# Sparse attention: queries transposed by DMA, first scores and maxima half a head further ahead; one weight block split in four

**Profile.** How to read it: one execution, slowest core, us unless ns; L and a number is a source line. 1 busy time by engine, 2 the same in 40 slices (tenths; PEclk the granted TensorE clock), 3 DMA queues, 4 the chain that set the end, 5 groups by cost and what they waited for, 6 DMA issues and landing times.

```text
span 853.6 us, 16381 instructions
## 1 busy us (share of the span) xinstructions
PE 827.9 (97%) x5785; PEld 686.6 (80%) x5785; DVE 552.8 (65%) x1544; ACT 493.1 (58%) x1183; POOL 484.2 (57%) x628
## 2 busy tenths in 40 slices
PE   6999998999999997999999999999999999999998
PEld 6999998888888885788888887778887677777786
DVE  4899988887887788461111113476789688888521
ACT  5446658887887886531334223444344889988620
POOL 2000315878887876344446343565674799999641
PEclk9999999899999999999999999999999999999999
DMA  6423232646456545242247222123312100100011
GB/s 220 134 88 96 80 115 82 132 118 117 94 126 118 124 83 130 69 141 78 74 119 156 94 65 82 51 99 105 98 51 99 50 2 3 51 2 3 2 50 49
DMA packets 100763, 73.60 MB, mean 86 GB/s; under 512 B 70197, under 2 KB 83786, under 8 KB 100682
## 3 DMA queue, kind: packets, MB, share of 16 engines
q1 hardware_dynamic: 100640, 72.55, 31.6%
q10 hardware_dynamic: 42, 0.01, 0.0%
HBM read 55.63 MB, written 2.10 MB: 68 GB/s over the span
## 4 chain that ended last, share of the span: by engine, by line
PE 79%; DVE 9%; ACT 5%; issue 3%; DMA 2%; SPq 1%; POOL 1%; ACTq 0%; DVEq 0%; POOLq 0%
PE bank L97 18%; PE bank L99 18%; PE bank L98 18%; PE bank L1286 3%; DVE w_lo L2198 2%; PE bank L510 2%; PE bank L492 2%; PE bank L519 2%; PE bank L511 2%; PE bank L1269 1%; DMA qkT<-k 1%; PE bank L599 1%; ACT prob L1678 1%; PE bank L600 1%; PE bank L598 1%
## 5 line engine op out<-in xcount | busy, mean ns | idle before, releaser
L2018 POOL TENSOR_TENSOR w_lo<-w_raw,w_hi 128x2048 fp32r<-128x2048 f32 (+1 forms) x26 | 118.4, 4554 | 124.2 <-ACT w_hi L1741 124.1
L97 PE MATMUL bank<-w_hi,h_hi 128*128 128x512 f32 (+3 forms) x472 | 171.4, 363 | 2.0 <-DVE h_lo L2118 1.0
L99 PE MATMUL bank<-w_hi,h_lo 128*128 128x512 f32 (+3 forms) x472 | 166.8, 353 | 0.0
L98 PE MATMUL bank<-w_lo,h_hi 128*128 128x512 f32 (+3 forms) x472 | 166.8, 353 | 0.0
L1741 ACT ACTIVATE w_hi<-w_raw 128x2048 fp32r<-128x2048 f32 (+1 forms) x26 | 49.2, 1892 | 94.0 <-PE bank L99 94.0
L97 PEld LDWEIGHTS bank<-w_hi,h_hi 128*128 128x128 f32 x472 | 88.8, 188 | 15.3 <-issue 3.7
L99 PEld LDWEIGHTS bank<-w_hi,h_lo 128*128 128x128 f32 x472 | 88.7, 188 | 11.5
L98 PEld LDWEIGHTS bank<-w_lo,h_hi 128*128 128x128 f32 x472 | 88.9, 188 | 10.1
L797 POOL TENSOR_TENSOR p<-kvr,p 128x512 f16<-128x512 f32 (+1 forms) x96 | 88.5, 942 | 10.3 <-ACT p L713 9.9
L97 PE MATMUL bank<-w_hi,c_hi 128*128 128x256 f32 (+1 forms) x224 | 78.6, 351 | 0.3 <-DVE w_lo L2277 0.2
L97 PE MATMUL bank<-w_hi,o_hi 128*128 128x512 f32 x192 | 77.7, 405 | 0.4 <-DVE o_lo L2354 0.4
(11 more groups left out here) (362 smaller groups left out, 2336.7 us busy)
## 6 DMA issues: line engine op xcount, KB each, us to landing
w_raw<-in_nsa_w_in SPq DMA_DIRECT2D x10, 1024.0 KB, 5.0
w_raw<-in_mla_w_in SPq DMA_DIRECT2D x8, 1024.0 KB, 5.1
w_raw<-in_mla_w_out SPq DMA_DIRECT2D x8, 1024.0 KB, 5.1
w_raw<-in_nsa_w_in SPq DMA_DIRECT2D x8, 984.0 KB, 5.0
w_raw<-in_nsa_w_out SPq DMA_DIRECT2D x4, 1024.0 KB, 5.1
w_raw<-in_mla_w_uq SPq DMA_DIRECT2D x7, 576.0 KB, 4.5
w_raw<-in_mla_w_ukv SPq DMA_DIRECT2D x15, 256.0 KB, 2.9
w_raw<-in_mla_w_in SPq DMA_DIRECT2D x4, 704.0 KB, 5.7
```

Of the source, the lines that this page charges most:

```text
L97: nc.tensor.matmul(out, a[0], b[0], start=start, stop=False)
L98: nc.tensor.matmul(out, a[0], b[1], start=False, stop=False)
L99: return nc.tensor.matmul(out, a[1], b[0], start=False, stop=stop)
L2018: nc.gpsimd.tensor_tensor(w_lo[g % 2][:, :, 0:width], w_raw[g % 2][:, :, 0:width], w_hi[g % 2][:, :, 0:width].bitcast(F32), ALU.subtract). ...
```

**Old kernel.**

| what | value |
|---|---|
| time, median of 3 | 854.2 us |
| profiled execution: time, span | 855.4 us, 853.6 us |
| granted TensorE clock, mean | 0.994 of full speed |
| TensorE busy in the span | 827.9 us (97%), 5785 multiplications |
| VectorE, ScalarE, GpSimd busy | 552.8, 493.1, 484.2 us |
| share of the last chain: TensorE, VectorE, ScalarE, DMA | 79%, 9%, 5%, 2% |
| exponential of the compressed scores, first and last head | starts at 671.4 and 800.1 us |
| first block of the output weights: ScalarE, then GpSimd | 1.9 us from 330.3, 4.5 us from 332.3 |
| TensorE idle before the first small term of the sparse attention | 0.46 us, at 666.34 |
| two multiplications of the compressed scores, start to start | 0.03 us (733.33 to 733.36) |
| DMA transpose of four key blocks in latent attention | 2.5 us to landing (median of 64) |

**Computes.**

```python
q = rope(rms_norm(q.reshape(B, S, NSA_HEADS, DK), g_q), pos, NSA_ROT)
s_c = einsum('btghd,bngd->bghtn', qc, k_cmp) * scale      # 31 compressed keys
o_c = einsum('bghtn,bngd->btghd', masked_softmax(s_c, ...), v_cmp)
s_s = einsum('btghd,bgtkd->bghtk', qc, k_g) * scale       # selected keys
o_s = einsum('bghtk,bgtkd->btghd', masked_softmax(s_s, ...), v_g)
s_w = einsum('btghd,bkgd->bghtk', qc, kb) * scale         # keys of the window
o_w = einsum('bghtk,bkgd->btghd', masked_softmax(s_w, ...), vb)
o = (gc[..., 0:1] * o_c + gc[..., 1:2] * o_s + gc[..., 2:3] * o_w) * silu(z)
x = x + o @ w_out
```

**Change tried.** Queries: ScalarE now copies a head of the normed queries, from SBUF, to fp16 (three buffers), VectorE subtracts to get the low part, and one transposing DMA, issued by SyncE, turns both parts into the query tile (four buffers, padded to 128 columns a block). Heads 0 and 1 are made during the input projection. The transposes on TensorE are gone. The first scores of head n + 1 begin in the second half of head n - 1; the maxima of head n + 1 are turned, and its compressed scores made, in the middle of head n. The three terms of the compressed scores are summed in PSUM, by three multiplications a block of queries instead of two, so VectorE reads them in one operation instead of two. Some of the PSUM banks change places. The first block of the latent layer's output weights is split in four parts, over four steps. The diff, cut to its core:

```diff
@@ -410,8 +410,12 @@
                         return p[n % 2][:, at:at + wide_of(u)].rearrange("p (c d) -> p c d", c=2)
-                    qT_hi = [at_slab(f"qT_hi{a}", 20 + 4 * a, [DK + 2, SEQ], F16) for a in range(2)]
-                    qT_lo = [at_slab(f"qT_lo{a}", 22 + 4 * a, [DK, SEQ], F16) for a in range(2)]
+                    QR, QS = 4, 3
+                    qT = [at_slab(f"qT{a}", 112 + 2 * a, [P, 2, SEQ], F16) for a in range(QR)]
+                    qT_hi = lambda n: qT[n % QR][0:DK + 2, 0, :]
+                    qT_lo = lambda n: qT[n % QR][0:DK, 1, :]
+                    q16 = [at_slab(f"q16_{a}", 128 + 2 * a, [P, 2, NT, P], F16) for a in range(QS)]
+                    q_head = lambda n: qs[:, :, n * DK:(n + 1) * DK]
                     o_sw = at_slab("o_sw", 28, [P, NT, 2, DV])
@@ -428,13 +432,13 @@
-                    score_bank, x_bank = bank[2:5], bank[7]
+                    score_bank, x_bank = [bank[2], bank[4], bank[3]], bank[7]
                     first_bank = lambda k: bank[k % 2 if k >= U else 4 + k % 2]
...
                     o_last = bank[6][:, 0:2 * DV1].rearrange("p (b d) -> p b d", b=2)
-                    max_bank = lambda n: bank[0] if n else bank[6]
-                    ct_at, cv_at = x_bank[:, 0:P], bank[6][:, 2 * P - NT:2 * P + NT * DV]
-                    q_turned, q_hi, q_lo, rows_set = sem("q_turned1"), sem("q_hi1"), sem("q_lo1"), sem("rows_set1")
+                    max_bank = lambda n: bank[1] if n else bank[6]
+                    ct_at, cv_at = x_bank[:, P:2 * P], bank[6][:, 2 * P - NT:2 * P + NT * DV]
+                    q_hi, q_lo, q_landed, rows_set = (sem(n) for n in ("q_hi1", "q_lo1", "q_landed1", "rows_set1"))
                     f_done, max_done, m_turned, m_in = sem("f_done1"), sem("max_done1"), sem("m_turned1"), sem("m_in1")
@@ -445,13 +449,28 @@
                     turn_bank = bank[0:2]
-                    out_bank = lambda c, t: bank[(2, 3, 4, 7, 5, 6, 0, 1)[NT * c + t]]
+                    out_bank = lambda c, t: bank[(2, 4, 3, 7, 5, 6, 0, 1)[NT * c + t]]
                     o1_turned, o1_hi_made, o1_lo_made = sem("o1_turned"), sem("o1_hi_made"), sem("o1_lo_made")
...
+                    def turn_q(sp, n):
+                        if n == 0:
+                            sp.wait_ge(rows_set, 2)
+                        sp.wait_ge(q_lo, n + 1)
+                        if n:
+                            sp.wait_ge(q_landed, 16 * n)
+                        if n >= QR:
+                            sp.wait_ge(s_done, U * (n - QR + 1))
+                        sp.dma_start_transpose(qT[n % QR][:, :, :].rearrange("d s (t c) -> d (s t) c", t=NT),
+                                               q16[n % QS][:, :, :, :].rearrange("p s t d -> p (s t d)")
+                                               ).then_inc(q_landed, 16)
                     def sync(sp):
+                        for n in range(2, H):
+                            turn_q(sp, n)
                         rows = nsa_w_out[0].rearrange("(k p) c -> p k c", p=P)
@@ -465,32 +484,25 @@
                     def tensor(pe):
-                        def turn_q(n):
-                            if n:
-                                pe.wait_ge(c_left, n)
-                            else:
+                        def first_scores(n, u):
+                            k = U * n + u
+                            i, branches = tile_of[u]
+                            tok, keys = slice(i * P, (i + 1) * P), (i + 1) * P
+                            if n == 0 and u == 0:
                                 pe.wait_ge(kt_hi, 2 * G + 1)
                                 pe.wait_ge(kt_lo, 2 * G + 1)
-                            if n % HPG == 0:
-                                pe.wait_ge(normed1, KCMP + 1 + NT * (n // HPG + 1))
-                            for t in range(NT):
-                                last = nc.tensor.transpose(x_bank[0:DK, t * P:(t + 1) * P],
-                                                           qs[:, t, n * DK:(n + 1) * DK], ident[:, :])
-                            last.then_inc(q_turned, 1)
-                        def first_scores(n, u):
-                            a, k = n % 2, U * n + u
-                            i, branches = tile_of[u]
-                            tok, keys = slice(i * P, (i + 1) * P), (i + 1) * P
                             if u == 0:
-                                pe.wait_ge(q_hi, n + 1)
+                                pe.wait_ge(q_landed, 16 * (n + 1))
                             if k >= 2:
                                 pe.wait_ge(max_done, k - 1)
+                            if n >= 2 and u == 1:
+                                pe.wait_ge(m_in, n)
+                            if n == 1 and u < 2:
+                                pe.wait_ge(n_left, NT * (NIN - 1) + u + 1)
                             b0, nb = branches[0], len(branches)
                             nc.tensor.matmul(first_bank(k)[:, 0:nb * keys].rearrange("p (b c) -> p b c", b=nb),
-                                             qT_hi[a][0:DK, tok], kT_hi[0:DK, b0:b0 + nb, n // HPG, 0:keys],
+                                             qT_hi(n)[0:DK, tok], kT_hi[0:DK, b0:b0 + nb, n // HPG, 0:keys],
                                              start=True, stop=True).then_inc(f_done, 1)
...
@@ -550,23 +561,18 @@
                                 mask(n, u)
-                                if u == 0 and n + 1 < H:
-                                    turn_q(n + 1)
                         def compressed_scores(n):
-                            a = n % 2
-                            pe.wait_ge(q_lo, n + 1)
                             for i in range(NT):
                                 tok = slice(i * P, (i + 1) * P)
-                                dst = x_bank[:, i * 2 * NC:(i + 1) * 2 * NC]
-                                nc.tensor.matmul(dst, qT_hi[a][0:DK, tok], kcT[:, :, n // HPG, :], start=True, stop=False)
-                                last = nc.tensor.matmul(dst[:, 0:NC], qT_lo[a][:, tok], kcT[:, 0, n // HPG, :],
-                                                        start=False, stop=True)
+                                dst = x_bank[:, i * NC:(i + 1) * NC]
+                                nc.tensor.matmul(dst, qT_hi(n)[0:DK, tok], kcT[:, 0, n // HPG, :], start=True, stop=False)
+                                nc.tensor.matmul(dst, qT_hi(n)[0:DK, tok], kcT[:, 1, n // HPG, :], start=False, stop=False)
+                                last = nc.tensor.matmul(dst, qT_lo(n)[:, tok], kcT[:, 0, n // HPG, :], start=False, stop=True)
                             last.then_inc(c_done, 1)
...
                             pe.wait_ge(c_exp, n + 1)
-                            pe.wait_ge(q_lo, min(n + 2, H))
                             nc.tensor.transpose(ct_at, c_e[:, :, :].rearrange("p i n -> p (i n)"),
...
@@ -646,26 +652,38 @@
+                        HALF_U = U // 2
                         def ahead(u):
...
                             first_scores(0, u + 1)
+                            if u + 2 == U:
+                                compressed_scores(0)
+                        def beside_last(k):
+                            if k == KP - 1:
+                                turn_max(0)
+                            elif k:
+                                first_scores(1, k - 1)
...
                             for n in range(H):
-                                more = n + 1 < H
-                                def beside(u):
-                                    if more:
-                                        first_scores(n + 1, u)
-                                    else:
-                                        turn_o(u)
-                                compressed_scores(n)
-                                turn_max(n)
+                                def beside(j):
+                                    ahead_n, u = n + 1 + (j + HALF_U) // U, (j + HALF_U) % U
+                                    if n + 1 == H:
+                                        turn_o(j)
+                                    elif ahead_n < H:
+                                        first_scores(ahead_n, u)
                                 start_scores(n)
+                                if n == 0:
+                                    first_scores(1, 2)
+                                    pe.wait_ge(r1_made, HALF_GATE)
                                 scores(n, 2)
@@ -680,25 +698,31 @@
                                 beside(2)
-                                beside(3)
                                 scores(n, 5)
                                 mask(n, 5)
+                                beside(3)
                                 turn_compressed(n)
+                                if n + 1 < H:
+                                    turn_max(n + 1)
+                                if n:
+                                    values(n - 1, 3)
+                                pe.wait_ge(ct_ready, n + 1)
```

(160 more changed lines are left out.)

**Predicted.** It took TensorE to stream almost without a gap in the sparse attention, with GpSimd's little idle as the limit on gains. From 854.2 us it took 9 us gross and gave back 4 for GpSimd: 849.2 us, range 844.0 to 854.5.

**Effect.** Slower: a run takes 1.6% more time than it did.

The changed kernel took 867.9 us (median of 4 runs, 866.3 to 868.8), beside 854.25 us before: the ratio is 1.0161, with a 95% interval of 1.0149 to 1.0174. It is 13.6 us slower. The profiled execution took 866.3 us, with a span of 864.5 us.

A forecast was written before the change was run, and what follows sets the result against it.

The forecast's parts named there:

- the turn of the maxima mid-head: Sparse attention: turning maxima mid-head removes most of TensorE's 4.6 us load wait for the row of maxima, say 3 us.
- Net 0.3 us a head: Sparse attention, TensorE: transposes leaving save 0.43 us a head, four more multiplications cost 0.12; 4.5 us over 15 heads.
- 4 us are lost to it: Sparse attention: GpSimd, busy 39.28 and 37.06 of 40 us, limits how far heads close up; 4 of 9 us lost.
- The rival that the prediction named: VectorE's two-SBUF-input subtraction slows GpSimd 0.8 us a head, its idle is used up: 857 us; chance of slower 0.10.
- The stage's start gains about 1 us: Start of the sparse attention stage: 0.46 us of idle and the turn ahead of it go, about 1 us.
- The weight block in four parts gains 0.5 us: Output weights' first block: splitting shortens the 2.9 us wait behind a softmax row by perhaps 0.5 us.
- The transposing DMA is hidden: Query transfer: the DMA, 2.5 us for half as much in the table, has over a head's time before its first reader.

**Why the prediction was wrong.**

The prediction was 849.2 us, faster, within 844.0 to 854.5; measured were 867.9 us against 854.25 before. The main cause is the new order of the sparse attention. With the order of before put back and all else of the change kept, the kernel took 861.3 us, 1.0067 of the time before instead of 1.0161, so the order alone costs 8.0 us. The forecast gave the order a gain of 3 us, and put nothing for what it does to VectorE's queue.

- **TensorE has small stalls, and the turn of the maxima mid-head takes 3 us of them away.** The wait for the row of maxima before the large terms did vanish (4.6 us of its loads' idle), but there was nothing to gain from it: in the kernel before, such a load waited 0.29 us and its multiplication still started 0.22 us after the one before it, like the multiplications ahead of it. And the step left out a cost. The compressed scores and the turn at the head's start had been TensorE's work while VectorE caught up. Now two first scores close the head, VectorE takes their maxima and reads the compressed scores before it scales the last outputs, and TensorE, through with the scores, stands for that scaling, up to 0.8 us a head, 10.2 us in 13 heads. With VectorE's scaling moved ahead of its last maxima this wait was gone and the kernel took 864.3 us (1.0108), 4.5 us less; with the maxima turned after the values as well it took 861.7 us (1.0074), 2.9 us less again. The rest of the 10.2 us came up as other waits: that for the exponentials grew from 0.7 to 5.2 us.
- **Net 0.3 us a head, 4.5 us in all, for the transposes that leave TensorE.** This gain did not arrive. With the queries by DMA alone, in the old order, the kernel took 858.4 us, 3.2 us longer than before. The transposes had run between the mask that lets the head's first exponentials start and the score that needs the bank which these free; without them TensorE waited about 0.35 us there, 5.4 us over 16 heads, beside 1.0 us in all before. Busy 40.00 of 40 us did not mean that the work set the pace. That the query part even lost time belongs to the next step.
- **GpSimd has little left, and 4 us are lost to it.** No run shows this limit: GpSimd idled 9.9 us for the probabilities before, 7.3 us with the query part alone and 11.0 us in the changed kernel. The rival that the prediction named, the new VectorE subtraction of two SBUF tensors slowing GpSimd by 0.8 us a head until its idle is used up, took place in part. GpSimd's first addition of the mix grew from 636 to 807 ns in the query part alone, and to 886 ns in the changed kernel, so by 0.17 and 0.25 us a head, and the idle was not used up. VectorE was held up as well: in the query part its subtraction took 1.1 us on average, beside 0.68 us for the old one. With the subtraction cut to one of 96 columns the kernel took 855.9 us, 2.5 us less than with the whole of it, and about as long as the kernel before (ratio 1.0010, 0.9999 to 1.0020). That the rival's 857 us lie near the 858.4 us of the query part is luck, as its mechanism had GpSimd as the limit. The Trainium skill (SBUF — State Buffer, Who interferes with whom) says that a VectorE instruction with two SBUF inputs contends with a GpSimd instruction that reads SBUF. The trace agrees: a subtraction of 4 elements a partition took 591 ns on average and 172 ns at the least, and a long one ended within 0.03 us of the GpSimd operation beside it.
- **The stage's start gains about 1 us.** It did not: TensorE waited 1.0 us for VectorE's last half gate, beside 0.46 us before. In VectorE's queue a query subtraction of 2.8 us now stands ahead of that step.
- **The weight block in four parts gains 0.5 us.** It costs 2.5 to 4.5 us: with the block in one piece again the changed kernel took 864.4 us (1.0108), and in the old order the same step was worth 2.5 us. It did shorten the waits behind the softmax rows, from 2.7 to 1.2 us, but the last part ends late, and the first output product waits 3.9 us for it. The prediction looked at the wait that the split shortens, and not at the reader of its last part. Part of the cost may be TensorE's clock: with the split it was granted 0.50 of full speed (1.2 GHz) for 6 us, after the clock had fallen while it stood idle, and with the block in one piece full speed in that stretch.
- **The transposing DMA is hidden.** It was: 3.1 us (median) from issue to landing, and no wait on it is among TensorE's waits in the stage.

The three parts, taken off one after the other, give 8.0 (order), 2.5 (block) and 3.2 us (queries), each good to some 2 us (an estimate from the intervals). Left open is how the 2.5 us of the subtraction divide between GpSimd's delay and VectorE's, how the block's cost divides between the wait and the clock, and why the new order, with its two waits moved, is no better than the old one (1.0074 and 1.0067); that ScalarE's exponentials then set the pace in both is read from TensorE's waits (5.2 and 5.4 us) and was not tried by making them shorter.

**What to carry to other kernels.**

Before work is taken off a busy engine, ask what that engine would wait for in the same place: here 0.43 us of transposes a head covered a wait of about 0.35 us for the exponentials. When work is moved within the queues of engines that run in order, follow each queue to the next thing that another engine needs from it; a step that hides one wait can put the next consumer behind two more instructions. When a long operation is cut into parts that are spread out, it is the end of the last part that its reader sees.

**What the runs showed of the hardware.**

A VectorE subtraction with both inputs in SBUF and GpSimd's elementwise work hold each other up in both directions. The subtraction of 384 elements a partition took 0.55 us at the least, 1.1 us on average beside GpSimd with the queries by DMA in the old order, and 2.8 us for the one that ran beside GpSimd's 4.6 us operation; GpSimd's addition of 256 elements went from 0.64 us to 0.81 us there and to 0.89 us in the changed kernel, and was back at 0.64 us with the subtraction cut to 4 elements. Before the change the subtraction read its first input from PSUM and took 0.68 us every time (675 to 687 ns), with GpSimd's addition at 636 ns.
